# Heads' splits moved into earlier pair steps, and the split projection re-spread over the last step, in a decoder layer

## The chip, the core and the metric

One core of a Trainium2 chip runs the whole program. The metric is the device time of one execution in microseconds (us), the median of several runs.

## What is computed

One decoder layer on 1024 tokens of width 1024, in float32: pre-norm, stick-breaking attention with 16 heads of 64 and a 4-head cross-attention into 256 memory tokens, one output projection over the 1280 head columns, and a SwiGLU feed-forward network. Cut to what matters here:

```python
def stick_breaking_mixer(h, w_in):
    q, k, v, xq = split_cols(h @ w_in, [D_MODEL, D_MODEL, D_MODEL, X_WIDTH])
    ...
    z = einsum('bhqd,bhkd->bhqk', qi, k) * SCALE
    log_fail = where(past, log_sigmoid(-z), 0.0)
    after = cumsum(log_fail, axis=3, reverse=True) - log_fail
    a = where(past, exp(log_sigmoid(z) + after), 0.0)
    return einsum('bhqk,bhkd->bhqd', a, v)

x = x + concatenate([mix, cross], axis=-1) @ w_out[i]
x = x + swiglu(rms_norm(x, ffn_norm[i]), w_gate[i], w_up[i], w_down[i])
```

## The kernel before, in words

**Split products.** TensorE multiplies fp32r operands. Every float32 operand is split in two: ScalarE copies it to an fp32r tile (the high part), and VectorE or GpSimd subtracts that from the source (the low part). A product is then three: high by high, high by low, low by high. Each matmul has a 128 x 128 stationary part and up to 512 columns.

**Pair steps.** The 16 heads are worked in 8 pairs (`PAIRS`), one step each, 0 to 7; `pe_step`, `act_step` and `dve_step` (lines 401, 489, 596) are the queues of one step, written out by hand. A step has 12 slots (`NU`, `UNITS`), one for each tile of scores: a block of 128 queries by 128 to 512 keys, for two heads. In a slot u TensorE transposes the weights of tile u (line 378), computes in even slots the scores of tiles u+2 and u+3 (line 368; tiles 12 and 13 are 0 and 1 of the next pair), does a piece of the next pair's projection of q, k, v (`pe_part`, line 340, 12 products), and in odd slots the products with the values for tiles u-1 and u (line 394). ScalarE makes the two sigmoids of a tile (`act_fail` line 454, `act_succ` line 460), the high part of the transposed weights (`act_high`, line 468), copies heads out of PSUM (`act_low_rows`, lines 479 and 480) in slots 2, 4, 8 and at the end, converts the next weights (line 435) and evacuates projections (line 442). VectorE scans the fail sigmoids (`dve_scan`, lines 554 and 559), multiplies (`dve_weights`, line 567, with a small copy on line 573), and makes the low parts (`dve_low` line 580, `dve_evac_half` line 539, `dve_w` line 530). GpSimd adds the heads' two parts (`pool_heads`, line 587). A step ends with eight transposes of the next pair's v (`pe_v`, line 351), their high part by ScalarE (`act_v`, line 447) and low part by VectorE (`dve_v`, line 544). In `dve_open` VectorE runs the scans and the multiply of the next pair's tile 1, then `dve_v`. The transposes of the next pair's slot 0 write the same PSUM banks and wait for `dve_v`; in steps before the last, six products of `pe_part` stand ahead of them.

**Loop and peeled steps.** Steps 0 to 5 run in a hardware loop of `LOOPS` = 3 passes of two steps; step 6 (`PAIRS - 2`) and step 7 (`last=True`) are written behind it on each engine.

**The output projection.** Its 1280 rows are 10 blocks of 128 (`OC`): blocks 0 to 7 are the head pairs, 8 and 9 the cross-attention. A split item is ("w", k, n), columns half n of block k of w_out, or ("o", k, half), tokens half `half` of block k of the heads. `act_split` (line 881) makes its high part, `split_low` (line 887) its low part: GpSimd for the first ten w items, VectorE for the others. The raw w_out blocks come by DMA on the SP queue into four slots of `wo_raw`, each reloaded when the low part of the item four before it is done (line 1794). Seven o items (`EX`: (o, k, 0) for k = 0 to 5 and (o, 0, 1)) have their high part in a place of their own, `ex_h`, and are moved by DMA after step 6 (line 1783). `PRE` are the items split during step 6, `SPLITS` those of step 7, with `SPLIT_RATE` of them per slot on ScalarE and `DVE_RATE` of the o items on VectorE; `LATER` and `SECOND` follow.

**Step 7** has no next pair, and its slots are filled with the projection instead (`pe_project`, line 1068): tiles i = 0 to 7 of 128 tokens by 512 columns, each 6 blocks by 3 = 18 products. `FILL` says which tile, or which half of its blocks (`LOWER`, `UPPER`, 9 products), stands in which slot, and `FILLED` after which slot ScalarE evacuates a tile (`act_part`, line 1083). Tiles 0 to 6 use one PSUM bank in turn, tile 7 (`ALONE`) another. Tiles 8 to 15 (blocks 8, 9, 6, 7 for the same columns) follow step 7. A slot with 9 products is called thin here, one with 18 thick.

```python
FILL = {0: [(0, LOWER)], 1: [(0, UPPER)], 2: [(1, LOWER)], 3: [(1, UPPER)], 4: [(2, None)], 5: [(3, LOWER)],
        6: [(3, UPPER)], 7: [(4, None)], 8: [(5, LOWER)], 9: [(5, UPPER)], 10: [(6, None)], 11: [(7, None)]}
```

Of the kernel before, what the change touches and what calls it, by code (L numbers as in the profile page):

```python
# [19 lines left out]
def trunk(nc, x, mem, norms, w_mem_kv, w_out, w_gate, w_up, w_down, sb_w_in, out):  # L20
# [35 lines left out]
    with ExitStack() as ctx:  # L56
# [344 lines left out]
        def pe_step(pe, s, par, last=False):  # L401
            for u in range(NU):
                if u:
                    pe_transposes(pe, s, u)
                if u % 2 == 0:
                    for ahead in (u + 2, u + 3):
                        if ahead < NU:
                            pe_scores(pe, s, ahead, par)
                        elif not last:
                            pe_scores(pe, s + 1, ahead - NU, 1 - par)  # L410
                if not last and u == 0:
                    pe_part(pe, s + 1, 1 - par, 0, 0, 2)
                    pe_transposes(pe, s, u)
                    pe_part(pe, s + 1, 1 - par, 0, 2, 4)
                elif not last:
                    pe_part(pe, s + 1, 1 - par, u // 2, 4 * (u % 2), 4 * (u % 2) + 4)
                else:
                    if u == 0:
                        pe_transposes(pe, s, u)
                    for i, some in FILL.get(u, ()):  # L420
                        pe_project(pe, i, some=some)
                if u % 2:
                    pe_values(pe, s, u, par)
            if not last:
                pe_v(pe, s + 1, 1 - par, 1 + TUSE * s + NU)
# [63 lines left out]
        def act_step(act, s, par, last=False):  # L489
            side = iter(SPLITS) if last else None  # L490
            for u in range(NU):
# [4 lines left out]
                act_high(act, s, u)  # L496
                if isinstance(s, int) and s == PAIRS - 2:
                    for i in PRE_AT.get(u, ()):
                        act_split(act, i)
# [17 lines left out]
                if u % 2:  # L517
                    act.wait_ge(s_pj, W0 + 6 * (s + 1) + u // 2 + 1)
                    act_evac_half(act, s + 1, u // 2, 1 - par)
            if not last:  # L520
                act_v(act, 1 - par, 1 + TUSE * s + NU)
# [66 lines left out]

        def dve_open(dve, s, par):

            dve_scan(dve, s, 1, 0)
            dve_scan(dve, s, 1, 1)
            dve_weights(dve, s, 1)
            dve_v(dve, par, TUSE * s)

        def dve_step(dve, s, par, last=False):
            side = iter([i for i in SPLITS if LOW[i][0] == 1])
            for u in range(NU):
# [10 lines left out]
                if nxt and u:  # L609
                    dve_weights(dve, *nxt)  # L610
                if isinstance(s, int) and s == PAIRS - 2:
                    for i in PRE_AT.get(u, ()):
                        if LOW[i][0] == 1:
                            split_low(dve, i)
                if last:
                    for _ in range(DVE_RATE[u]):
                        split_low(dve, next(side))
            if not last:
                dve_open(dve, s + 1, 1 - par)

# [77 lines left out]

        PRE_AT = {1: [EX[0]], 4: [EX[1]], 5: [EX[2]], 8: [EX[3]], 9: [EX[4]],
                  10: [("w", 0, 0), ("w", 1, 0), EX[5]], 11: [("w", 2, 0), ("w", 3, 0), EX[6]]}  # L700
        PRE = [i for u in sorted(PRE_AT) for i in PRE_AT[u]]
        SPLITS = [("w", k, 0) for k in range(4, EARLY)] + [("o", k, 1) for k in range(1, EARLY)]
        SPLITS += [i for k in LATE_ORDER for i in (("w", k, 0), ("o", k, 0))]
# [5 lines left out]
        for i in PRE + SPLITS + LATER + SECOND:  # L709
# [3 lines left out]
        W_ORDER = [i for i in PRE + SPLITS + SECOND if i[0] == "w"]  # L713
        SPLIT_RATE = (2, 1, 1, 1, 1, 1, 1, 1, 2, 2, 2, 0)
        DVE_RATE = (0, 0, 1, 1, 1, 1, 1, 0, 1, 1, 1, 1)
        LOWER, UPPER = (0, 1, 2), (3, 4, 5)
        FILL = {0: [(0, LOWER)], 1: [(0, UPPER)], 2: [(1, LOWER)], 3: [(1, UPPER)], 4: [(2, None)], 5: [(3, LOWER)],
                6: [(3, UPPER)], 7: [(4, None)], 8: [(5, LOWER)], 9: [(5, UPPER)], 10: [(6, None)], 11: [(7, None)]}
        FILLED = {1: 0, 3: 1, 4: 2, 6: 3, 7: 4, 9: 5, 10: 6, 11: 7}
        assert sum(SPLIT_RATE) == len(SPLITS) and sum(DVE_RATE) == sum(i[0] == "o" for i in SPLITS)  # L720
# [1027 lines left out]
        block = ctx.enter_context(nc.Block())  # L1748
        LOOPS = (PAIRS - 2) // 2

        @block.sync
        def _(sp):
# [15 lines left out]
            with sp.Fori(0, LOOPS) as m:  # L1768
                for par in range(2):
                    for k in range(6):  # L1770
                        load_w(sp, 2 * m + par + 1, k)
            for k in range(6):
                load_w(sp, PAIRS - 1, k)

            sp.wait_ge(s_wl, W1)
            for N in range(2 * OC):
                if N == 2:
                    sp.wait_ge(s_pj, W1 - 2)
                if N == 8:
                    sp.wait_ge(s_pj, W1)  # L1780
                    sp.wait_ge(s_sh, HIGH[EX[-1]])
                    for i in EX:
# [33 lines left out]
        def _(pool):  # L1816
# [15 lines left out]
            with pool.Fori(0, LOOPS) as m:  # L1832
                for par in range(2):
                    for u in GROUP_END:
                        pool_heads(pool, 2 * m + par, u)
            for u in GROUP_END:
                if u == NU - 1:
# [36 lines left out]
        def _(act):  # L1874
# [66 lines left out]
            with act.Fori(0, LOOPS) as m:  # L1941
                for par in range(2):
                    act_step(act, 2 * m + par, par)
            act_step(act, PAIRS - 2, 0)
            act_step(act, PAIRS - 1, 1, last=True)
# [53 lines left out]
        def _(dve):  # L1999
# [72 lines left out]
            with dve.Fori(0, LOOPS) as m:  # L2072
                for par in range(2):
                    dve_step(dve, 2 * m + par, par)
            dve_step(dve, PAIRS - 2, 0)
            dve_step(dve, PAIRS - 1, 1, last=True)
# [54 lines left out]
        def _(pe):  # L2131
# [62 lines left out]
            with pe.Fori(0, LOOPS) as m:  # L2194
                for par in range(2):
                    pe_step(pe, 2 * m + par, par)
            pe_step(pe, PAIRS - 2, 0)
            pe_step(pe, PAIRS - 1, 1, last=True)
# [37 lines left out]
```

## Time and profile before

| | |
|---|---|
| median of 3 runs | 1351.06 us (1350.65 to 1351.36) |
| profiled execution | 1350.92 us, its span 1349.1 us |
| granted TensorE clock, mean | 0.997 |
| TensorE (PE) busy | 1324.6 us, 98% |
| VectorE (DVE) busy | 1039.4 us, 77% |
| ScalarE (ACT) busy | 685.5 us, 51% |
| GpSimd (POOL) busy | 419.5 us, 31% |

Times are microseconds from the start of the span. PE is TensorE, DVE VectorE, ACT ScalarE, POOL GpSimd. L378 is line 378 of the listing. The steps 0 to 7 lie between 131 and 620 us, some 60 us each. What stands in brackets behind an instruction is the idle time of its engine just before it, and whose result ended it. A TensorE matmul is drawn up to its modelled end, so that neighbours overlap. A row with "x2" holds two instructions that follow each other.

### The profile page before, as it was taken

How to read it: one execution, taken by the hardware profiler on the slowest of the kernel's cores; microseconds unless marked ns; L12 is line 12 of the kernel's file. 1: busy time of each engine (PE TensorE's matmuls, PEld its weight loads, DVE VectorE, ACT ScalarE, POOL GpSimd, SP SyncE). 2: the span in 40 equal slices, each digit the busy share in tenths (PEclk: the TensorE clock that was granted, in tenths of full speed). 3: DMA queues.
4: the chain of work that ended last, by engine and by line, in shares of the span. 5: the costliest groups of instructions: out<-in, count | busy, mean ns of one | idle time of the engine just before them, and what ended most of it. 6: DMA issues, size and time to landing. Idle time of an engine off the chain costs nothing.

```text
span 1349.1 us, 20596 instructions
## 1 busy us (share of the span) xinstructions
PE 1324.6 (98%) x6854; PEld 1090.2 (81%) x6854; DVE 1039.4 (77%) x1222; ACT 685.5 (51%) x1202; POOL 419.5 (31%) x309
## 2 busy tenths in 40 slices
PE   7999999999999999999999999999999999999999
PEld 4877888888888887778888788888888888888887
DVE  6677889897988989985348877878777687877866
ACT  6667666666676666773245334333333334334341
POOL 1000000000000000313014955648465474654731
PEclk9999999999999999999999999999999999999999
DMA  6100101001000101303301221211212112121103
GB/s 249 32 24 17 32 25 32 26 21 31 23 23 24 38 16 48 102 17 121 98 17 49 69 67 50 64 55 39 70 39 71 61 39 70 31 71 56 52 32 125
DMA packets 91477, 71.76 MB, mean 53 GB/s; under 512 B 4256, under 2 KB 75936, under 8 KB 91424
## 3 DMA queue, kind: packets, MB, share of 16 engines
q1 hardware_dynamic: 91424, 71.07, 16.9%
q8 instruction: 31, 0.51, 0.2%
q14 instruction: 22, 0.18, 0.0%
HBM read 65.03 MB, written 4.19 MB: 51 GB/s over the span
## 4 chain that ended last, share of the span: by engine, by line
PE 91%; DVE 3%; ACT 2%; POOL 2%; issue 1%; DMA 1%; SPq 0%; ACTq 0%; DVEq 0%; POOLq 0%
PE ps L1362 28%; PE ps L340 17%; PE ps L1537 14%; PE ps L1068 7%; PE ps L394 5%; PE ps L378 5%; PE ps L368 4%; PE ps L309 3%; PE ps L1592 2%; PE ps L1147 1%; PE ps L848 1%; PE ps L788 1%; POOL f L1215 1%; DVE succ L567 1%; PE ps L991 1%
## 5 line engine op out<-in xcount | busy, mean ns | idle before, releaser
L1547 DVE TENSOR_TENSOR x<-ps,x 128x2048 f32<-128x2048 f32 x70 | 160.2, 2289 | 93.4 <-PE ps L1537 93.4
L587 POOL TENSOR_TENSOR o_t<-o_t,pv_low 128x256 f32 x24 | 22.7, 944 | 470.6 <-ACT o_t L480 470.6
L1330 DVE TENSOR_TENSOR part_l<-part_x,part_h 128x512 fp32r<-128x512 f32 x140 | 141.6, 1035 | 26.5 <-POOL part_x L1308 17.8
L1525 POOL TENSOR_TENSOR bl<-bx_B,bh 128x512 fp32r<-128x512 f32 x70 | 91.6, 1310 | 196.0 <-ACT bh L1521 196.0
L340 PE MATMUL ps<-hh,w_h 128*128 128x512 f32 x336 | 140.5, 418 | 0.0
L468 ACT ACTIVATE a_h<-ps 128x256 fp32r<-128x256 f32 (+2 forms) x96 | 78.0, 812 | 121.3 <-PE ps L378 120.6
L340 PE MATMUL ps<-hh,w_l 128*128 128x512 f32 x336 | 132.0, 393 | 0.0
L340 PE MATMUL ps<-hl,w_h 128*128 128x512 f32 x336 | 131.4, 391 | 0.0
L1362 PE MATMUL ps<-ft_h,part_h 128*128 128x512 f32 x320 | 124.5, 389 | 0.0
L1362 PE MATMUL ps<-ft_l,part_h 128*128 128x512 f32 x320 | 124.5, 389 | 0.0
L1362 PE MATMUL ps<-ft_h,part_l 128*128 128x512 f32 x320 | 124.5, 389 | 0.0
L580 DVE TENSOR_TENSOR a_l<-ps,a_h 128x256 fp32r<-128x256 f32 (+2 forms) x96 | 91.5, 953 | 38.4 <-ACT a_h L468 38.2
L1373 ACT ACTIVATE kept<-ps 128x512 f32<-128x512 f32 x60 | 35.7, 595 | 162.5 <-PE ps L1362 162.4
L1537 PE MATMUL ps<-bh,ah 128*128 128x512 f32 x280 | 108.9, 389 | 0.0
L1537 PE MATMUL ps<-bl,ah 128*128 128x512 f32 x280 | 108.9, 389 | 0.0
L554 DVE TENSOR_TENSOR_SCAN fail<-fail,own 128x129 f32<-128x129 f32 (+3 forms) x128 | 104.7, 845 | 0.0
L1362 PE MATMUL ps<-f_h,part_h 128*128 128x512 f32 x240 | 94.3, 393 | 2.4 <-DVE part_l L1330 2.4
L1521 ACT ACTIVATE bh<-bx_B 128x512 fp32r<-128x512 f32 x70 | 44.2, 631 | 101.8 <-PE ps L1537 99.3
L567 DVE TENSOR_TENSOR succ<-fail,succ 128x256 f32<-128x256 f32 (+2 forms) x96 | 94.4, 983 | 0.3
L1323 ACT ACTIVATE part_h<-part_x 128x512 fp32r<-128x512 f32 x140 | 83.0, 621 | 22.2 <-POOL part_x L1297 14.6
L1362 PE MATMUL ps<-f_l,part_h 128*128 128x512 f32 x240 | 94.0, 392 | 0.0
L1362 PE MATMUL ps<-f_h,part_l 128*128 128x512 f32 x240 | 93.9, 391 | 0.0
(286 smaller groups left out, 3413.6 us busy)
## 6 DMA issues: line engine op xcount, KB each, us to landing
w_raw<-in_sb_w_in SPq DMA_DIRECT2D x52, 256.0 KB, 2.8
bx_B<-in_w_down SPq DMA_DIRECT2D x44, 256.0 KB, 3.1
part_x<-in_w_gate SPq DMA_DIRECT2D x40, 256.0 KB, 2.9
part_x<-in_w_up SPq DMA_DIRECT2D x40, 256.0 KB, 2.9
wo_raw<-in_w_out SPq DMA_DIRECT2D x20, 256.0 KB, 2.9
x_in<-in_x SPq DMA_DIRECT2D x8, 512.0 KB, 7.3
x<-in_x SPq DMA_DIRECT2D x16, 256.0 KB, 5.3
out<-x SPq DMA_DIRECT2D x16, 256.0 KB, 2.0
```

What stands on the lines that cost most here:

```text
L340: mm = pe.matmul(j_ps[:, 0], w[:, kc // 4, kc % 4], h[:, kc, half * BANK:(half + 1) * BANK], start=(kc == 0 and i == 0), stop=(kc == KC - ...
L468: act.activation(a_h[:, :, 0:w // P, col * P:(col + 1) * P], t_ps[:, :, 0:w].rearrange("p h (j q) -> p h j q", q=P), ACT.Copy).then_inc(s_ ...
L554: dve.tensor_tensor_scan(back, back, own[:, BANK - w:BANK + 1][:, ::-1], 0.0, ALU.mult, ALU.max).then_inc(s_scan, 1)
L567: done = dve.tensor_tensor(g, f[:, :, 1:w + 1], g, ALU.mult)
L580: dve.tensor_tensor(a_l[:, :, 0:w // P, c], t_ps[:, :, 0:w].rearrange("p h (j q) -> p h j q", q=P), a_h[:, :, 0:w // P, c].bitcast(F32), A ...
L1068: mm = pe.matmul(out_bank(i), o[:, t % 4 * P:t % 4 * P + P], w[k][:, :], start=(at_ == 0 and j == 0), stop=(at_ == len(order) - 1 and j == 2))
L1323: act.activation(part_h[p][:, :, :].rearrange(flat), part_x[m][p][:, :, :].rearrange(flat), ACT.Copy).then_inc(s_fh, 1)
L1330: dve.tensor_tensor(part_l[m][p][:, :, :].rearrange(flat), part_x[m][p][:, :, :].rearrange(flat), part_h[p][:, :, :].rearrange(flat).bitca ...
L1362: mm = pe.matmul(product_bank(m, p), w[:, k], g[:, k], start=(p in (0, 1, 3) and k == 0 and i == 0), stop=(k == 3 and i == 2), skip_group_ ...
L1525: pool.tensor_tensor(bl[(par + k) % 2][:, :], bx[B_OPS[k]][:, :], bh[(par + k) % 2][:, :].bitcast(F32), ALU.subtract).then_inc(s_bw, 1)
L1537: mm = pe.matmul(ps[:, t], g[:, t * P:(t + 1) * P], w[:, :], start=(k in (0, 4, 5) and i == 0), stop=(i == 2), skip_group_check=True)
L1547: dve.tensor_tensor(o, ps[:, 0:4], o, ALU.add).then_inc(s_x2, 1)
```

## The change

Steps 4 and 5 are taken out of the loop: it is cut to two passes (`LOOPS` = 2, steps 0 to 3), and steps 4, 5 and 6 stand behind it. The seven `EX` items are split in slot 5 of steps 4, 5, 6 and in slot 11 of the same steps (two in step 4); VectorE's part of the latter stands in `dve_open`, between the multiply of tile 1 and `dve_v`. The w items 0 and 1 stay in slot 10 of step 6 and 2 and 3 in slot 11, behind (o, 5, 0); 4 and 5 move from step 7 to the end of step 6 (`PRE_END`, ahead of `act_v` on ScalarE, ahead of the last `pool_heads` of the step on GpSimd). In step 7 block 0 of tile 0 is multiplied ahead of the transposes of slot 0; slots 0 to 5 and 10, 11 are thin and 6 to 9 thick (before, 4, 7, 10 and 11 were thick). The rates of the splits change with it. The diff, with the repeated edits of the loops cut:

```diff
--- before.py
+++ after.py
@@ -416,6 +416,7 @@
                     pe_part(pe, s + 1, 1 - par, u // 2, 4 * (u % 2), 4 * (u % 2) + 4)
                 else:
                     if u == 0:
+                        pe_project(pe, 0, some=(0,))
                         pe_transposes(pe, s, u)
                     for i, some in FILL.get(u, ()):
                         pe_project(pe, i, some=some)
@@ -494,8 +495,8 @@
                 if u == 0:
                     act_fail(act, s, 2)
                 act_high(act, s, u)
-                if isinstance(s, int) and s == PAIRS - 2:
-                    for i in PRE_AT.get(u, ()):
+                if isinstance(s, int):
+                    for i in PRE_AT.get((s, u), ()):
                         act_split(act, i)
                 if last:
                     for _ in range(SPLIT_RATE[u] // 2):
@@ -517,6 +518,9 @@
                 if u % 2:
                     act.wait_ge(s_pj, W0 + 6 * (s + 1) + u // 2 + 1)
                     act_evac_half(act, s + 1, u // 2, 1 - par)
+            if isinstance(s, int) and s == PAIRS - 2:
+                for i in PRE_END:
+                    act_split(act, i)
             if not last:
                 act_v(act, 1 - par, 1 + TUSE * s + NU)
             act_low_rows(act, s, NU - 1)
@@ -586,12 +590,18 @@
             both = heads_at(s, g, slice(0, P))
             pool.tensor_tensor(both, both, pv_low[:, :], ALU.add).then_inc(s_o, 1)
 
-        def dve_open(dve, s, par):
+        def dve_open(dve, s, par, between=()):
 
             dve_scan(dve, s, 1, 0)
             dve_scan(dve, s, 1, 1)
             dve_weights(dve, s, 1)
+            for i in between:
+                split_low(dve, i)
             dve_v(dve, par, TUSE * s)
+
+        def early_halves(s, u):
+
+            return [i for i in PRE_AT.get((s, u), ()) if i[0] == "o"] if isinstance(s, int) else []
 
         def dve_step(dve, s, par, last=False):
             side = iter([i for i in SPLITS if LOW[i][0] == 1])
@@ -608,15 +618,14 @@
                 dve_low(dve, s, u)
                 if nxt and u:
                     dve_weights(dve, *nxt)
-                if isinstance(s, int) and s == PAIRS - 2:
-                    for i in PRE_AT.get(u, ()):
-                        if LOW[i][0] == 1:
-                            split_low(dve, i)
+                if u < NU - 1:
+                    for i in early_halves(s, u):
+                        split_low(dve, i)
                 if last:
                     for _ in range(DVE_RATE[u]):
                         split_low(dve, next(side))
             if not last:
-                dve_open(dve, s + 1, 1 - par)
+                dve_open(dve, s + 1, 1 - par, early_halves(s, NU - 1))
 
         s_last = sem("last_tile_weights_done")
         s_m = [sem(f"mem{t}_loaded") for t in range(MT)]
@@ -696,10 +705,14 @@
         LATE_ORDER = (8, 9, 6, 7)
 
 
-        PRE_AT = {1: [EX[0]], 4: [EX[1]], 5: [EX[2]], 8: [EX[3]], 9: [EX[4]],
-                  10: [("w", 0, 0), ("w", 1, 0), EX[5]], 11: [("w", 2, 0), ("w", 3, 0), EX[6]]}
-        PRE = [i for u in sorted(PRE_AT) for i in PRE_AT[u]]
-        SPLITS = [("w", k, 0) for k in range(4, EARLY)] + [("o", k, 1) for k in range(1, EARLY)]
+        PEELED = PAIRS - 4
+        PRE_AT = {(PEELED, 5): [("o", 0, 0)], (PEELED, NU - 1): [("o", 1, 0), ("o", 0, 1)],
+                  (PEELED + 1, 5): [("o", 2, 0)], (PEELED + 1, NU - 1): [("o", 3, 0)],
+                  (PEELED + 2, 5): [("o", 4, 0)], (PEELED + 2, NU - 2): [("w", 0, 0), ("w", 1, 0)],
+                  (PEELED + 2, NU - 1): [("o", 5, 0), ("w", 2, 0), ("w", 3, 0)]}
+        PRE_END = [("w", 4, 0), ("w", 5, 0)]
+        PRE = [i for at_ in sorted(PRE_AT) for i in PRE_AT[at_]] + PRE_END
+        SPLITS = [("o", k, 1) for k in range(1, EARLY)]
         SPLITS += [i for k in LATE_ORDER for i in (("w", k, 0), ("o", k, 0))]
         LATER = [("o", k, 1) for k in LATE_ORDER]
         SECOND = [("w", k, 1) for k in range(OC)]
@@ -711,12 +724,12 @@
             made[e] += 1
             LOW[i] = (e, made[e])
         W_ORDER = [i for i in PRE + SPLITS + SECOND if i[0] == "w"]
-        SPLIT_RATE = (2, 1, 1, 1, 1, 1, 1, 1, 2, 2, 2, 0)
-        DVE_RATE = (0, 0, 1, 1, 1, 1, 1, 0, 1, 1, 1, 1)
+        SPLIT_RATE = (1, 1, 1, 1, 1, 1, 1, 1, 1, 2, 2, 0)
+        DVE_RATE = (0, 1, 1, 1, 1, 1, 0, 0, 0, 0, 3, 1)
         LOWER, UPPER = (0, 1, 2), (3, 4, 5)
-        FILL = {0: [(0, LOWER)], 1: [(0, UPPER)], 2: [(1, LOWER)], 3: [(1, UPPER)], 4: [(2, None)], 5: [(3, LOWER)],
-                6: [(3, UPPER)], 7: [(4, None)], 8: [(5, LOWER)], 9: [(5, UPPER)], 10: [(6, None)], 11: [(7, None)]}
-        FILLED = {1: 0, 3: 1, 4: 2, 6: 3, 7: 4, 9: 5, 10: 6, 11: 7}
+        FILL = {0: [(0, (1, 2))], 1: [(0, UPPER)], 2: [(1, LOWER)], 3: [(1, UPPER)], 4: [(2, LOWER)], 5: [(2, UPPER)],
+                6: [(3, None)], 7: [(4, None)], 8: [(5, None)], 9: [(6, None)], 10: [(7, LOWER)], 11: [(7, UPPER)]}
+        FILLED = {1: 0, 3: 1, 5: 2, 6: 3, 7: 4, 8: 5, 9: 6, 11: 7}
         assert sum(SPLIT_RATE) == len(SPLITS) and sum(DVE_RATE) == sum(i[0] == "o" for i in SPLITS)
         ALONE = 7
 
@@ -1746,7 +1759,7 @@
         FLOOPS = (FC - 3) // 2
         assert FLOOPS * 2 + 3 == FC
         block = ctx.enter_context(nc.Block())
-        LOOPS = (PAIRS - 2) // 2
+        LOOPS = (PAIRS - 4) // 2
 
         @block.sync
         def _(sp):
@@ -1769,8 +1782,9 @@
                 for par in range(2):
                     for k in range(6):
                         load_w(sp, 2 * m + par + 1, k)
-            for k in range(6):
-                load_w(sp, PAIRS - 1, k)
+            for s in range(PEELED + 1, PAIRS):
+                for k in range(6):
+                    load_w(sp, s, k)
 
             sp.wait_ge(s_wl, W1)
             for N in range(2 * OC):
@@ -1778,7 +1792,7 @@
                     sp.wait_ge(s_pj, W1 - 2)
                 if N == 8:
                     sp.wait_ge(s_pj, W1)
-                    sp.wait_ge(s_sh, HIGH[EX[-1]])
+                    sp.wait_ge(s_sh, max(HIGH[i] for i in EX))
                     for i in EX:
                         sp.dma_start(o_h[i[1]][i[2]][:, :].bitcast(F32), ex_h[i][:, :].bitcast(F32)).then_inc(s_mvd, 16)
                 if N == OC + 4:
@@ -1833,6 +1847,9 @@
                 for par in range(2):
                     for u in GROUP_END:
                         pool_heads(pool, 2 * m + par, u)
+            for s in range(PEELED, PAIRS - 2):
+                for u in GROUP_END:
+                    pool_heads(pool, s, u)
             for u in GROUP_END:
                 if u == NU - 1:
                     for i in PRE:
@@ -1941,7 +1958,8 @@
             with act.Fori(0, LOOPS) as m:
                 for par in range(2):
                     act_step(act, 2 * m + par, par)
-            act_step(act, PAIRS - 2, 0)
+            for s in range(PEELED, PAIRS - 1):
+                act_step(act, s, s % 2)
             act_step(act, PAIRS - 1, 1, last=True)
             for i in range(FILLED[NU - 1], NT):
                 act_part(act, i)
...
@@ -2194,7 +2213,8 @@
             with pe.Fori(0, LOOPS) as m:
                 for par in range(2):
                     pe_step(pe, 2 * m + par, par)
-            pe_step(pe, PAIRS - 2, 0)
+            for s in range(PEELED, PAIRS - 1):
+                pe_step(pe, s, s % 2)
             pe_step(pe, PAIRS - 1, 1, last=True)
             for i in range(FILLED[NU - 1] + 1, 2 * NT):
                 pe_project(pe, i)
```

## Rows read from the trace of the kernel before

**Rows 1.** The page, part 4: the chain of work that ended last, by engine

```profile
PE 91%; DVE 3%; ACT 2%; POOL 2%; issue 1%; DMA 1%; SPq 0%; ACTq 0%; DVEq 0%; POOLq 0%
```

**Rows 2.** Timeline, TensorE: start us, us, engine, line, operation, tiles, count; value transposes open steps

```profile
432.94 1.03 PE L351 MATMUL ps<-ident,v_t 128*128 128x128 f32 x8
...
493.13 1.03 PE L351 MATMUL ps<-ident,v_t 128*128 128x128 f32 x8
...
555.23 1.03 PE L351 MATMUL ps<-ident,v_t 128*128 128x128 f32 x8
```

**Rows 3.** Waits, TensorE, 480 to 660: who waited, for whom, us, times, longest

```profile
PE ps L378 <- DVE succ L567: 1.2, 3, 0.6
...
PE ps L378 <- DVE fail L573: 0.7, 1, 0.7
```

**Rows 4.** Timeline, TensorE, three of those waits (in brackets: idle before, releaser)

```profile
528.17 1.09 PE L378 MATMUL ps<-ident,succ 128*128 128x128 f32 x8 [0.38 <-DVE succ L567]
...
558.85 0.41 PE L378 MATMUL ps<-ident,succ 128*128 128x128 f32 x2 [1.17 <-DVE v_s L544]
...
564.41 0.51 PE L1068 MATMUL ps<-wo_h,ex_h 128*128 128x512 f32 x1 [0.93 <-POOL wo_l L887]
```

**Rows 5.** Timeline, TensorE and VectorE, slots 9 to 11 of step 7

```profile
606.43 0.38 PE L394 MATMUL ps<-a_h,v_s 128*128 128x256 f32 x1 [0.91 <-DVE a_l L580]
...
608.36 0.84 PE L378 MATMUL ps<-ident,succ 128*128 128x128 f32 x6
...
611.66 1.79 DVE L567 TENSOR_TENSOR succ<-fail,succ 128x1024 f32<-128x1024 f32 x1
...
613.51 1.09 PE L378 MATMUL ps<-ident,succ 128*128 128x128 f32 x8
...
618.32 0.39 PE L1068 MATMUL ps<-wo_h,o_l 128*128 128x512 f32 x1
```

**Rows 6.** Timeline, VectorE: slot 3 of step 5, the opens of steps 5 and 6

```profile
450.30 0.41 DVE L567 TENSOR_TENSOR succ<-fail,succ 128x256 f32<-128x256 f32 x1
...
495.26 1.23 DVE L544 TENSOR_TENSOR v_s<-ps,v_s 128x1024 fp32r<-128x1024 f32 x1 [2.08 <-ACT v_s L447]
...
551.83 1.21 DVE L580 TENSOR_TENSOR a_l<-ps,a_h 128x1024 fp32r<-128x1024 f32 x1
552.96 0.99 DVE L567 TENSOR_TENSOR succ<-fail,succ 128x256 f32<-128x256 f32 x1
553.88 1.78 DVE L887 TENSOR_TENSOR o_l<-o_t,ex_h 128x512 fp32r<-128x512 f32 x1
555.58 1.26 DVE L554 TENSOR_TENSOR_SCAN fail<-fail,own 128x257 f32<-128x257 f32 x2
556.88 0.69 DVE L567 TENSOR_TENSOR succ<-fail,succ 128x512 f32<-128x512 f32 x1
557.49 1.22 DVE L544 TENSOR_TENSOR v_s<-ps,v_s 128x1024 fp32r<-128x1024 f32 x1
```

**Rows 7.** Timeline, GpSimd, low parts of w_out, and VectorE beside the third

```profile
552.38 1.29 POOL L887 TENSOR_TENSOR wo_l<-wo_raw,wo_h 128x512 fp32r<-128x512 f32 x1 [1.68 <-ACT wo_h L881]
...
553.63 1.47 POOL L887 TENSOR_TENSOR wo_l<-wo_raw,wo_h 128x512 fp32r<-128x512 f32 x1
...
560.65 1.82 POOL L887 TENSOR_TENSOR wo_l<-wo_raw,wo_h 128x512 fp32r<-128x512 f32 x1 [0.88 <-ACT wo_h L881]
...
561.29 1.99 DVE L554 TENSOR_TENSOR_SCAN fail<-fail,own 128x385 f32<-128x385 f32 x1
```

**Rows 8.** Timeline, VectorE and TensorE, slots 6 and 7 of step 5

```profile
464.97 1.22 DVE L567 TENSOR_TENSOR succ<-fail,succ 128x1024 f32<-128x1024 f32 x1
...
466.64 1.04 PE L378 MATMUL ps<-ident,succ 128*128 128x128 f32 x8
```

**Rows 9.** Timeline, ScalarE: high parts of w_out 0, 1; copy of the values

```profile
546.49 1.15 ACT L881 ACTIVATE wo_h<-wo_raw 128x512 fp32r<-128x512 f32 x2
...
556.30 1.03 ACT L447 ACTIVATE v_s<-ps 128x1024 fp32r<-128x1024 f32 x1 [1.50 <-PE ps L351]
```

More of the change, by code:

```diff
@@ L2074, in _ @@
                     dve_step(dve, 2 * m + par, par)
-            dve_step(dve, PAIRS - 2, 0)
+            for s in range(PEELED, PAIRS - 1):
+                dve_step(dve, s, s % 2)
             dve_step(dve, PAIRS - 1, 1, last=True)
@@ L2196, in _ @@
                     pe_step(pe, 2 * m + par, par)
-            pe_step(pe, PAIRS - 2, 0)
+            for s in range(PEELED, PAIRS - 1):
+                pe_step(pe, s, s % 2)
             pe_step(pe, PAIRS - 1, 1, last=True)
```

## The prediction

> **What bounds the kernel now.** The chain of waits first: TensorE's own work is 91% of the span, no other engine over 3% [rows 1]. So a copy taken off VectorE or ScalarE gives nothing by itself; only a hole in TensorE's queue can be closed. The eight value transposes, which end each pair step, are a clock for that. From one to the next step 5 takes 60.19 us and step 6, the one that holds the eleven `PRE` splits, 62.10 [rows 2]: 1.91 us are lost there. The waits of TensorE in steps 6 and 7 name the holders: weights not multiplied (`dve_weights`), in step 6 three times, in step 7 once behind the copy of line 573 [rows 3]; the value parts of step 7 (`dve_v`) and the low part of w_out block 5, which GpSimd makes late [rows 4]; and one `dve_low` [rows 5]. The idle time in brackets is some 0.16 us short of what is lost, since the drawn length of a 512-column product (0.39) is longer than the step from one to the next: from the transposes at 613.51 to the last of 18 products at 618.32 it is 4.8 us, some 0.8 of them transposes, so a product costs 0.23.
>
> **VectorE and GpSimd exclude each other.** In slot 3 of step 5 a multiply of 256 columns takes 0.41 us; at 552.96 the same one takes 0.99, while GpSimd is in a low part from 552.38 to 553.67 [rows 6, 7]: it began when that ended. GpSimd's next low part, at 553.63, takes 1.47, because it first let VectorE's multiply end at 553.95; and VectorE's split at 553.88 takes 1.78 where 0.6 to 0.7 is its own, because it waited until 555.0. Likewise the scan of 385 columns at 561.29: 1.99 beside a low part. They take turns, and each turn costs VectorE 1.0 us. Operations with a PSUM input (`dve_low`, `dve_v`) keep their length: 1.21 and 1.22 in the same stretch [rows 6]. The Trainium skill, GPSIMD Engine Reference, section Key points, says that GpSimd shares its SBUF interfaces with VectorE and contends with instructions that have two SBUF inputs; these rows agree and add the price. It speaks against this change, which queues four low parts at the end of step 6 instead of two; without it my sum would be 3.2 us lower (first rival).
>
> **The sum, part by part (minus is faster).**
>
> (a) *Slot 5 of steps 4, 5, 6 gets a split.* VectorE is in one unbroken run there up to the multiply for tile 7, which ends at 464.97 + 1.22 = 466.19; TensorE takes it up at 466.64 [rows 8]. The split adds 0.6 (553.88 to 555.58, less the turn), so it ends at 466.79 and TensorE, 0.05 behind it, comes 0.2 late. In step 6 before, with splits in slots 4 and 5, the same place was held for 0.38 [rows 4], which fits. VectorE catches up before slot 10. Three times: **+0.6** (0 to +1.2). ScalarE's copy in the slot delays only `act_fail` for tile 7, which VectorE needs after the split.
>
> (b) *Slots 1, 4, 8, 9, 10 of step 6 lose theirs.* Of the 1.91 us, what w_out blocks 0 and 1 cause in slot 10 stays (GpSimd's turn in front of the multiply for tile 11: of the three waits, 1.2 in all [rows 3], the longest 0.56 to 0.6 and the one of 0.38 [rows 4], 0.23 is left, 0.4 with the 0.16); the rest goes: **-1.5** (-1.9 to -1.0).
>
> (c) *Slots 11 of steps 4 and 5.* VectorE has 2.08 us idle before the value part (495.26) [rows 6]; two splits take 1.2 in step 4, one 0.6 in step 5. ScalarE makes two copies in 1.15 [rows 9] ahead of the copy of v_t, which by my estimate is still done before the value transposes need it. **0**; without that cover it would be the 0.6 or 1.2 itself. The SP queue is not moved there.
>
> (d) *The end of step 6.* ScalarE: the split of (o, 5, 0) now comes ahead of blocks 2 and 3, so GpSimd starts block 2 0.5 later (552.9); the copies of blocks 4 and 5 fit in ScalarE's 1.50 idle before the value copy [rows 9]. Their raws are loaded once the low parts of 0 and 1 are done, in time. GpSimd then has blocks 2, 3, 4, 5 and its head addition without a gap, and VectorE has the multiply for tile 0, two scans, the multiply for tile 1 and the split before `dve_v`. Taking turns, in the times of the old trace: first multiply 554.05 to 554.45, scans from 555.45 and 557.1, multiply from 558.8, after the head addition the split from 559.95, value part 560.5 to 561.75. Before, it ran from 557.49 and ended at 558.71 [rows 6], and the transposes stood at 558.85 [rows 4]. So these come 2.95 later. Three products of tile 0 now run ahead of them: 0.7 off. **+2.25** (-0.95 if no turn is taken: TensorE was ready at 558.85 - 1.17 = 557.7, with the three products at 558.4, and the value part at 558.5).
>
> (e) *Blocks 4 and 5 are ready early.* The wait of 0.93 at 564.41 [rows 4], and a small one on block 4: **-1.2**. Nothing is late next: both low parts end before the late transposes.
>
> (f) *Slots 1 to 5 of step 7* are all thin now (9 products), with five splits on VectorE. VectorE's turns with blocks 4 and 5 are over by then. I set it at **0**: one wait more for a multiply against one less for the evacuation of tile 2. Bounds: -0.8, and five times 0.6 = +3.0 if each split reaches TensorE.
>
> (g) *Slots 6 to 9 are thick* (18 products, 4.1 us). The waits in slots 8 and 9, 0.7 [rows 3] and 0.91 [rows 5], each with 0.16, go: VectorE has two scans, `dve_low` and a multiply a slot, each of some 1.2 as in [rows 6, 8], together 4.9; TensorE has 4.1, the transposes' 0.8 and scores or values of 1 to 2. **-1.9** (-1.9 to -0.9).
>
> (h) *Slots 10 and 11 are thin.* In slot 10 nothing covers the round of transposes, ScalarE's high copy, `dve_low`, multiply. It took from 608.36 to 613.45 (611.66 + 1.79, with one GpSimd turn in it) [rows 5]; TensorE, with 18 products, stood at 613.51 almost without loss. Now it has 9, 2.05 us less, and the round is as long: +2.05. In slot 11 three splits precede the last `dve_low`, which then ends 3.4 after the transposes (transposes, ScalarE's copy and `dve_low` took from 608.36 to 611.66), where TensorE is done after 2.05 + 0.85: +0.5. Less what it lost before, **+2.4** (+1.4 to +2.6).
>
> Queues: SP issues the raws of blocks 4 to 9 as early as GpSimd frees a slot, the seven moves of `ex_h` after the same end of step 6; none is on a path. GpSimd's head addition of step 6 comes about 1 us later, and ScalarE's next rows (slot 2 of step 7) need it much later. The code of two more steps lies outside the loop; the step lengths in and out of it agree but for the splits, so 0. What follows step 7 shifts as a whole.
>
> Sum: 0.6 - 1.5 + 0 + 2.25 - 1.2 + 0 - 1.9 + 2.4 = **+0.65**. Against the profiled execution's 1350.92 (span 1349.1) that is 1351.6, and the median of the runs, 1351.06, is 0.14 above it. **Forecast 1351.5 us**: the hole is moved rather than closed. About 0.2% (2.7 us) is what a measurement of this kernel can tell from no change: below 1348.4 is faster, above 1353.8 slower.
>
> **Rivals.**
>
> 1. *The turns hardly cost at the end of step 6*: blocks 4 and 5 come after the value part, or VectorE gets in first. Then (d) is -0.95 instead of +2.25 and the time is 1351.5 - 3.2 = 1348.3, a little lower with (a) at 0. For it: GpSimd was idle 1.68 between blocks 1 and 2 [rows 7], so there is air, and a late raw would push block 5 back. Against: every such pair in the rows takes turns.
>
> 2. *Slower: the splits of slots 1 to 5 in step 7 reach TensorE.* Thin slots give it 2 us less work than thick ones; if VectorE's run is the longer in each, the five splits stand on the path: +3.0 instead of 0, 1354.5 us. It decides where VectorE has no idle time before `dve_low` in these slots. For it: a slot with 9 products already waited on VectorE (606.43 [rows 5]). Against: five splits stood in slots 2 to 6 before, and the transposes of these slots wait for no multiply [rows 3].
>
> 3. *The loop part differs* (steps 4, 5 cost more than 0.4): part of the range, no case of its own.
>
> **How the numbers follow.** Forecast 0.65 (1349.5 to 1353.3), first rival 0.22, second 0.13. Nearly all of the first lies below the bound of 0.2%, and little of the forecast does: faster 0.22; slower 0.13 and a little of the forecast's top: 0.15; same 0.63. The range holds both rivals' nearer parts and the bounds of (d) and (f): 1347.9 to 1354.3.
>
> **What would show it.** Value transposes at the ends of steps 4 and 5 60.2 to 60.5 apart; step 6 about 60.8. VectorE's scans and multiply at the end of step 6 each 1.0 longer, and TensorE waiting for `dve_v` 3 us instead of 1.17: if that wait is below 1, (d) fails and the time is under 1349. No wait on `wo_l`. The waits in slots 8 and 9 gone, one of 2 us before the transposes of slot 11. Several waits of 0.5 in slots 1 to 5 would be the second rival. A new wait in the projection after step 7, or on a raw of w_out, would prove the sum incomplete.

## The result, and the profile after

| | before | changed |
|---|---|---|
| median of 22 runs each, on the same chips | 1350.04 us (1348.71 to 1351.83) | 1352.31 us (1351.14 to 1354.05) |
| ratio | | 1.0017 (95% interval 1.0012 to 1.0023), +2.3 us |
| the profiled execution | 1350.92 us, span 1349.1 | 1352.67 us, span 1350.9 |

The kernel is slower by 0.17%, within the bound of 0.2% that the prediction called no change; the time lies inside its range. The median before, 1351.06 when three runs were known, is 1350.04 with 22: so the change costs 2.3 us, where 0.65 was forecast, and the time itself comes out only 0.8 us above the forecast of 1351.5.

Starts differ from execution to execution: over the first 31 us TensorE was granted 0.94 of its clock in the profile before and 1.00 in the one after, and the pair steps begin 1.4 us earlier after. So the traces are compared from the value transposes that end step 0 (192.16 before, 190.73 after) to the last value product of step 7 (620.34 and 622.11): **428.18 us before, 431.38 after, +3.20**. What follows step 7 is alike: 728.8 us from there to the end of either span.

The value transposes of the changed kernel that end steps 3 to 6 (the window of the first row ended before the last of the eight):

```profile
371.33 0.93 PE L351 MATMUL ps<-ident,v_t 128*128 128x128 f32 x7
...
431.76 1.04 PE L351 MATMUL ps<-ident,v_t 128*128 128x128 f32 x8
...
492.22 1.04 PE L351 MATMUL ps<-ident,v_t 128*128 128x128 f32 x8
...
553.18 1.03 PE L351 MATMUL ps<-ident,v_t 128*128 128x128 f32 x8
```

Step 4 took 60.20 before (372.74 to 432.94), step 5 60.19 and step 6 62.10 [rows 2]; now they take 60.43, 60.46 and 60.96. Up to here the change has won 0.6 us. Then the waits of TensorE from 480 to 660 us (who waits, for whom, us, times, longest):

```profile
PE ps L378 <- DVE v_s L548: 3.3, 1, 3.3
PE ps L378 <- DVE succ L571: 2.2, 2, 2.0
PE ps L394 <- DVE a_l L584: 0.6, 2, 0.3
```

The wait on the low part of w_out [rows 4] is gone and so are those of slots 8 and 9 [rows 3, 5]. One of 3.3 us on the value part and one of 2.0 on a multiply have come. The first, on VectorE and GpSimd at the end of step 6, beside [rows 6, 7]:

```profile
550.90 1.52 DVE L571 TENSOR_TENSOR succ<-fail,succ 128x256 f32<-128x256 f32 x1
552.34 3.42 DVE L558 TENSOR_TENSOR_SCAN fail<-fail,own 128x257 f32<-128x257 f32 x2
555.79 1.59 DVE L571 TENSOR_TENSOR succ<-fail,succ 128x512 f32<-128x512 f32 x1
557.31 1.21 DVE L900 TENSOR_TENSOR o_l<-o_t,ex_h 128x512 fp32r<-128x512 f32 x1
558.44 1.21 DVE L548 TENSOR_TENSOR v_s<-ps,v_s 128x1024 fp32r<-128x1024 f32 x1
...
550.84 6.00 POOL L900 TENSOR_TENSOR wo_l<-wo_raw,wo_h 128x512 fp32r<-128x512 f32 x4 [2.19 <-ACT wo_h L894]
556.97 0.99 POOL L591 TENSOR_TENSOR om_t<-om_t,pv_low 128x256 f32<-128x256 f32 x1
```

GpSimd makes four low parts without a gap, 550.84 to 556.84, 1.5 each, where the shortest of [rows 7] is 1.29. The two scans, 1.26 together before, take 3.42; the multiply of 256 columns 1.52 instead of its own 0.41, that of 512 columns 1.59 instead of 0.69; the split, 0.68 long in kernel b below, takes 1.21 beside the head addition of 556.97. `dve_v` keeps its 1.21 and begins 3.15 us after its input was ready (ScalarE's copy ended at 555.29). In TensorE's queue:

```profile
556.14 0.40 PE L1081 MATMUL ps<-wo_h,o_l 128*128 128x512 f32 x1
559.80 0.66 PE L378 MATMUL ps<-ident,succ 128*128 128x128 f32 x2 [3.26 <-DVE v_s L548]
...
561.11 0.63 PE L1081 MATMUL ps<-wo_h,o_l 128*128 128x512 f32 x1
561.54 0.63 PE L1081 MATMUL ps<-wo_h,ex_h 128*128 128x512 f32 x1
...
565.62 0.39 PE L1081 MATMUL ps<-wo_h,o_l 128*128 128x512 f32 x1
```

TensorE issued its three early products by 556.4 and waited until 559.80. Behind that wait the products follow each other in **0.43 us instead of 0.23** until 565.4. The granted clock of these stretches (columns: the stretch, its length, busy time of PE, PEld, DVE, ACT and POOL with counts, granted clock, DMA share, GB/s):

```profile
560.00:566.00 6.00, 6.00 (x19) 4.84 (x19) 3.60 (x5) 3.69 (x6) 0.00 (x0) 0.55 0.38 125
566.00:572.00 6.00, 6.00 (x46) 4.96 (x45) 5.81 (x7) 4.86 (x11) 1.03 (x1) 1.00 0.01 1
```

0.55 means that it ran at 1.2 GHz for nearly all of the stretch from 560 to 566, and at 2.4 GHz again from 566 on. The prediction had no such term, though the kernel before shows such a fall in the feed-forward part, behind a wait of 2.36 us (rows of the kernel before):

```profile
751.11 0.80 PE L1362 MATMUL ps<-f_h,part_h 128*128 128x512 f32 x1 [2.36 <-DVE part_l L1330]
...
745.00:750.00 5.00, 3.76 (x17) 2.79 (x15) 2.51 (x2) 1.15 (x3) 5.00 (x3) 1.00 0.03 5
750.00:755.00 5.00, 3.89 (x10) 3.15 (x11) 5.00 (x5) 0.52 (x2) 3.69 (x3) 0.66 0.66 204
```

The mean granted clock is 0.66 in the stretch behind it and 1.00 in the one before. At last slots 10 and 11, beside [rows 5]:

```profile
611.63 1.06 PE L378 MATMUL ps<-ident,succ 128*128 128x128 f32 x8
...
614.93 1.77 DVE L571 TENSOR_TENSOR succ<-fail,succ 128x1024 f32<-128x1024 f32 x1
616.62 1.28 DVE L900 TENSOR_TENSOR o_l<-o_t,o_h 128x512 fp32r<-128x512 f32 x2
...
616.75 1.09 PE L378 MATMUL ps<-ident,succ 128*128 128x128 f32 x8 [2.00 <-DVE succ L571]
```

The round from the transposes at 611.63 to the multiply's end at 616.70 is 5.1 us long as before, and TensorE, with 9 products, waits 2.0 of it.

### The profile page after: what moved, and what is told of

The parts are those of the page before. It is cut to its first block, busy times and chain, and to the rows that moved or that the text cites. A ratio compares the mean times of both kernels' runs of the same rounds, so it can differ in the third digit from the quotient of the medians.

```text
span 1350.9 us, 20269 instructions
## 1 busy us (share of the span) xinstructions
PE 1326.4 (98%) x6854; PEld 1092.2 (81%) x6854; DVE 1042.3 (77%) x1222; ACT 685.5 (51%) x1202; POOL 421.7 (31%) x309
## 4 chain that ended last, share of the span: by engine, by line
PE 90%; DVE 4%; ACT 2%; POOL 2%; issue 1%; DMA 1%; SPq 0%; DVEq 0%; POOLq 0%; ACTq 0%
PE ps L1375 28%; PE ps L340 16%; PE ps L1550 14%; PE ps L1081 7%; PE ps L394 5%; PE ps L378 5%; PE ps L368 4%; PE ps L309 3%; PE ps L1605 2%; PE ps L1160 1%; DVE succ L571 1%; PE ps L861 1%; PE ps L801 1%; POOL f L1228 1%; PE ps L1004 1%
## 5 line engine op out<-in xcount | busy, mean ns | idle before, releaser
L591 POOL TENSOR_TENSOR o_t<-o_t,pv_low 128x256 f32 (+1 forms) x24 | 23.4, 975 | 468.8 <-ACT o_t L481 468.8
L558 DVE TENSOR_TENSOR_SCAN fail<-fail,own 128x129 f32<-128x129 f32 (+3 forms) x128 | 108.5, 875 | 0.0
```

Of the source, the lines that this page charges most:

```text
L558: dve.tensor_tensor_scan(back, back, own[:, BANK - w:BANK + 1][:, ::-1], 0.0, ALU.mult, ALU.max).then_inc(s_scan, 1)
```

## The experiments

Ratios are against the kernel before, in runs on the same chip, with 95% intervals. "Length" is the stretch defined above, from the end of step 0 to the last value product, in the one profiled execution. The last column counts the timed runs whose mean granted clock, over the whole span, was 0.997 or less; the falls at the start and near 750 us, which all these kernels can have, are in it.

| kernel | ratio | length, us | clock in steps 4 to 7 fell behind | runs at 0.997 or less |
|---|---|---|---|---|
| before | 1 | 428.18 | none | 14 of 81 |
| changed | 1.0017 (1.0012 to 1.0023) | 431.38 | wait of 3.3 | 18 of 22 |
| changed, profiled again | | 430.37 | wait of 2.0 | |
| a: hole filled | 1.0014 (1.0006 to 1.0023) | 430.26 | wait of 2.0 | 9 of 12 |
| b: blocks 4, 5 back | 0.9996 (0.9987 to 1.0005) | 428.21 | none | 1 of 11 |
| c: old thick slots | 1.0011 (1.0002 to 1.0019) | 428.25 | none | 8 of 12 |
| d: low parts 4, 5 tiny | 0.9992 (0.9983 to 1.0001) | 427.69 | wait of 2.0 | 5 of 11 |
| e: value part first | 0.9999 (0.9990 to 1.0008) | 427.26 | none | 9 of 11 |
| f: early splits in slots 3, 4 | 1.0013 (1.0004 to 1.0022) | 431.70 | both | 10 of 11 |
| g: c, e and f | 0.9973 (0.9964 to 0.9983) | 425.38 | none | 1 of 10 |
| i: g, thick slots 8 to 11 | 0.9982 (0.9973 to 0.9992) | 425.67 | none | 2 of 11 |
| j: before, early block 0 alone | 0.9998 (0.9989 to 1.0007) | 428.15 | none | 1 of 11 |

**a. The hole filled with idle products**

```diff
                     if u == 0:
+                        wait_split(pe, ("w", 0, 0))
+                        wait_split(pe, ("o", 0, 0))
+                        for _ in range(14):
+                            pe.matmul(out_bank(0), ex_h["o", 0, 0][:, 0:P], wo_h[0][:, :], start=True, stop=True)
                         pe_project(pe, 0, some=(0,))
```

> The changed kernel with 14 products put in front of the three of tile 0 that precede the first transposes of step 7; their result is overwritten, so they only keep TensorE busy in the hole. They take 14 x 0.23 = 3.2 us of the 3.4 us hole. Theory 1 (the hole makes the granted clock fall for some 5.5 us, which costs 2.6 us beyond the hole): the value part still ends at the same place, TensorE's wait for it is under 0.4 us, the products behind it stay 0.23 apart and the time is 2 to 3 us below the changed kernel's, level with the kernel before (ratio 0.999 to 1.0005). Theory 2 (the slow products at 560 to 565 have another cause, for instance the seven moves by DMA at that time): they stay 0.43 apart, ratio 1.0017 as for the changed kernel.

The waits and the clock, behind it the stretch of slots 10 and 11:

```profile
PE ps L378 <- DVE succ L575: 2.5, 3, 2.0
...
560.00:566.00 6.00, 5.99 (x31) 4.62 (x30) 4.99 (x7) 3.62 (x6) 0.00 (x0) 1.00 0.70 246
616.00:621.00 5.00, 4.50 (x18) 3.73 (x19) 4.08 (x6) 1.02 (x1) 0.00 (x0) 0.69 0.15 52
```

The wait for the value part is gone and the clock stays at 1.00 from 560 to 566, while the DMA engines are busier (0.70) than in the changed kernel's slow stretch (0.38): theory 2 falls for that place. But the clock now fell behind the wait of 2.0 us, to 0.69 between 616 and 621. The length is 1.1 us less than in the changed kernel's profile, not 2 to 3, and the ratio 1.0014: the expectation missed, since filling one hole left the other. That the filling kept the clock up is not shown by this one profile: in h it stayed up behind the open hole as well.

**h. The changed kernel again**

> The changed kernel itself, profiled once more, for the clock: whether the granted clock falls to about half behind the same waits again. If the fall depends only on the length of the wait, it falls at 560 us, behind the wait of 3.3 us, as before; if it depends on more than that, it may fall behind the wait of 2.0 us in slot 10 or not at all, and the time is then 1 to 3 us less than with it.

```profile
560.84 0.41 PE L378 MATMUL ps<-ident,succ 128*128 128x128 f32 x2 [3.27 <-DVE v_s L548]
...
561.32 0.40 PE L1081 MATMUL ps<-wo_l,ex_h 128*128 128x512 f32 x1
561.55 0.40 PE L1081 MATMUL ps<-wo_h,o_l 128*128 128x512 f32 x1
...
617.88 0.63 PE L1081 MATMUL ps<-wo_l,o_h 128*128 128x512 f32 x1
618.30 0.63 PE L1081 MATMUL ps<-wo_h,o_l 128*128 128x512 f32 x1
```

The same wait, 3.27 us, and this time products 0.23 apart behind it; 0.43 apart in slot 11 instead. So the fall is not tied to the length of one wait. The length of the stretch is 1.0 us less, as expected, but the whole run, 1352.65 us, is no shorter: its start ran at 0.94. Over all profiles the fall came behind 2 of the 4 waits of 3.3 us, and behind 4 of the 7 of 2.0 us, and nowhere else in steps 4 to 7. At 560 us it cost 2.1 us (559.80 to the values of slot 3 at 574.75 took 14.95; here 560.84 to 573.66, 12.82), in slot 11 some 1.0 (the transposes at 615.67 to the last value product 6.35, in the first profile, without a fall, 5.36). Without it, the three profiles with the change's order (changed, h, a) come to 429.3, 429.4 and 429.3: **+1.1 us is what the order itself costs**. The timed runs agree: three of a stood at a clock of 1.000 and took 1349.9 us on average, the 14 of the kernel before at 1.000 in the same rounds 1348.9.

The table's last column shows how common the falls are. Of the kernels with a wait of 3.3 or 2.0 us in step 7, five have two thirds or more of their runs at 0.997 or less and d has 5 of 11; of the four with neither wait, at most a fifth. The profile of the kernel before has both of the shared falls and stands at 0.997; at 0.996 or less there are 10 of the 22 runs of the changed kernel and none of the 81 before. The exception is b, which keeps the wait of 2.0 us and has 1 of 11. So a long wait raises the chance of a fall; what else decides stays open.

**b. Blocks 4 and 5 in step 7 again**

```diff
-        PRE_END = [("w", 4, 0), ("w", 5, 0)]
-        SPLITS = [("o", k, 1) for k in range(1, EARLY)]
+        PRE_END = []
+        SPLITS = [("w", 4, 0), ("w", 5, 0)] + [("o", k, 1) for k in range(1, EARLY)]
-        SPLIT_RATE = (1, 1, 1, 1, 1, 1, 1, 1, 1, 2, 2, 0)
+        SPLIT_RATE = (2, 2, 1, 1, 1, 1, 1, 1, 1, 2, 2, 0)
```

> The changed kernel with w_out blocks 4 and 5 split in slot 0 of step 7 again, as before the change (one part undone). Theory 1 (four GpSimd low parts in turn with VectorE make the value part late): two turns fewer, so the value part ends 2 us or more earlier, TensorE's wait for it is below 1 us, the clock stays at full speed; the wait on block 5 of about 1 us returns. Sum against the changed kernel: -2.3 (hole) - 2.6 (clock) + 1.1 = -3.8, ratio to the kernel before about 0.9989. Theory 3 (the loss is in the thin slots 10 and 11 and in slot 5 of the earlier steps): nothing changes, ratio 1.0017.

```profile
PE ps L1081 <- POOL wo_l L900: 1.3, 2, 0.9
PE ps L378 <- DVE v_s L548: 0.8, 1, 0.8
```

The hole shrinks from 3.3 to 0.8 and two waits on blocks 4 and 5 come back, 1.3 in all: net 1.1 us under the changed order with the clock up, 3.2 under its profile. In time it is the level of the kernel before; the 0.9989 of theory 1 lies in the interval, the 1.0017 of theory 3 does not.

**d. The low parts of blocks 4 and 5 without their work**

```diff
+            if i in PRE_END:
+                low, src, high = low[:, 0:8], src[:, 0:8], high[:, 0:8]
             eng.tensor_tensor(low, src, high.bitcast(F32), ALU.subtract).then_inc(s_sl[e], 1)
...
-                for j, (o, w) in enumerate(((high, wo_h), (high, wo_l), (o_l[k][t // 4], wo_h))):
+                low_w = wo_h if n == 0 and k in (4, 5) else wo_l
+                for j, (o, w) in enumerate(((high, wo_h), (high, low_w), (o_l[k][t // 4], wo_h))):
```

> The changed kernel in which GpSimd's low parts of w_out blocks 4 and 5 (left columns half) are 8 columns wide instead of 512, and TensorE takes the high part in their place, so the low part of these two blocks is left out of the product; the number of products, copies and semaphores is the same. Theory 1: two turns of 1.0 us fall away in front of the value part, the hole is 1.3 us instead of 3.3, the clock stays: -2.0 - 2.6 = -4.6 us, ratio to the kernel before about 0.9983. If VectorE is not held by GpSimd's work but by the order of ScalarE's copies, nothing changes: 1.0017.

```profile
553.49 2.36 DVE L558 TENSOR_TENSOR_SCAN fail<-fail,own 128x257 f32<-128x257 f32 x2
555.89 0.69 DVE L571 TENSOR_TENSOR succ<-fail,succ 128x512 f32<-128x512 f32 x1
556.50 0.68 DVE L902 TENSOR_TENSOR o_l<-o_t,ex_h 128x512 fp32r<-128x512 f32 x1
...
551.99 3.86 POOL L902 TENSOR_TENSOR wo_l<-wo_raw,wo_h 128x512 fp32r<-128x512 f32 x4 [2.19 <-ACT wo_h L894]
...
PE ps L378 <- DVE v_s L548: 0.8, 1, 0.8
```

This kernel leaves the low parts of blocks 4 and 5 out of the product. All order and semaphores are as in the change, only GpSimd's four low parts take 3.86 us instead of 6.00, and the hole is 0.8 instead of 3.3. The 2.5 us are 1.06 in the scans, 0.90 in the multiply (the two turns, 1.0 each) and 0.53 in the split, which no longer runs beside the head addition: the term that the expected 1.3 lacked. So VectorE was held by GpSimd's work. The ratio fell by 0.0025, not 0.0034. In the profile the clock fell behind the wait of 2.0; the four timed runs at a clock of 0.999 took 1347.8 to 1348.1 us, close to the 0.9983 expected.

**c. The old places of the thick slots**

```diff
-        FILL = {... 4: [(2, LOWER)], 5: [(2, UPPER)], 6: [(3, None)], 7: [(4, None)], 8: [(5, None)], 9: [(6, None)],
-                10: [(7, LOWER)], 11: [(7, UPPER)]}
+        FILL = {... 4: [(2, None)], 5: [(3, LOWER)], 6: [(3, UPPER)], 7: [(4, None)], 8: [(5, LOWER)], 9: [(5, UPPER)],
+                10: [(6, None)], 11: [(7, None)]}
-        FILLED = {1: 0, 3: 1, 5: 2, 6: 3, 7: 4, 8: 5, 9: 6, 11: 7}
+        FILLED = {1: 0, 3: 1, 4: 2, 6: 3, 7: 4, 9: 5, 10: 6, 11: 7}
```

> The changed kernel with the old places of thick and thin slots (4, 7, 10 and 11 thick; 8 and 9 thin), the three early products kept. Theory 1: the hole and the slow clock stay; the wait of 2.0 us before the last tile's transposes and the 0.3 behind it go, waits of 0.7 to 1.1 in slots 8 and 9 return: net 0 to -1 us, ratio 1.0010 to 1.0017. Theory 3 (the thin slots 10 and 11 are the loss): -2 us or more, ratio at or below 1.0003.

```profile
PE ps L378 <- DVE v_s L548: 3.3, 1, 3.3
PE ps L378 <- DVE succ L571: 1.2, 3, 0.7
```

The hole is unchanged, the 2.0 is gone, 0.7 is back behind slot 8 (one of the three) and 0.4 in slot 9. Its length is 1.1 us less than the changed order's 429.3. Its profile has the hole of 3.3 us, and no fall of the clock behind it nor in slot 10; in 8 of its 12 timed runs the mean clock was low all the same. The ratio is what theory 1 expected.

**e. The value part first**

```diff
+            if isinstance(s, int) and s == PAIRS - 1:
+                dve_v(dve, par, TUSE * s)
             dve_weights(dve, s, 1)
             for i in between:
                 split_low(dve, i)
-            dve_v(dve, par, TUSE * s)
+            if not (isinstance(s, int) and s == PAIRS - 1):
+                dve_v(dve, par, TUSE * s)
```

> The changed kernel with one move: at the opening of step 7 VectorE makes the low part of the values ahead of the multiply for tile 1 and the split of (o, 5, 0) instead of behind them; all GpSimd low parts stay where the change has them. Theory 1 (the hole is VectorE's queue in front of that value part, lengthened by the turns): two VectorE operations and up to two turns come behind it, so it ends about 2.6 us earlier, TensorE waits for it under 1 us, and the step from the first value transposes to the last value product is 2.5 us shorter where the clock stays up, more than that against a changed kernel whose clock fell: ratio to the kernel before about 0.998 to 0.9988. If the multiply of tile 1 becomes late instead, a new wait before the second transposes of step 7 gives most of it back (ratio 1.000 or more).

```profile
552.51 3.42 DVE L558 TENSOR_TENSOR_SCAN fail<-fail,own 128x257 f32<-128x257 f32 x2
555.85 1.19 DVE L548 TENSOR_TENSOR v_s<-ps,v_s 128x1024 fp32r<-128x1024 f32 x1
556.97 0.67 DVE L571 TENSOR_TENSOR succ<-fail,succ 128x512 f32<-128x512 f32 x1
...
PE ps L378 <- DVE v_s L548: 0.5, 1, 0.5
PE ps L378 <- DVE a_l L584: 0.3, 1, 0.3
```

`dve_v` begins 2.50 us after the value transposes (553.35) instead of 5.26, TensorE waits 0.5 for it, and the multiply behind it costs no wait; a new one of 0.3 comes before the second transposes. The length is 2.0 us under 429.3. The timed runs gained 0.0018 and stayed above the expected 0.9988. The wait of 2.0 in slot 10 is still there, and the clocks of the timed runs fit a fall there: nine of eleven stood at 0.997 and took 1350.1 us on average, the other two, at 0.998 and 1.000, 1348.3 and 1347.9. The place of the fall in those nine is not shown; the one profile is the run at 1.000.

**f. The early splits where VectorE is idle**

```diff
-                    for i in PRE_AT.get((s, u), ()):
+                    for i in PRE_AT.get((s, u + 2 if u == 3 else u), ()) if u != 5 else ():
                         act_split(act, i)
...
-                if u < NU - 1:
-                    for i in early_halves(s, u):
+                if u < NU - 1 and u != 5:
+                    for i in early_halves(s, 5 if u == 4 else u):
```

> The changed kernel with the splits of slot 5 in steps 4, 5 and 6 moved: ScalarE's part to slot 3, where it had idle time, VectorE's part to slot 4, ahead of its idle time of 1.57 us before the scans of tile 6. If term (a) is right (no cover in slot 5), the steps 4 and 5 are 60.19 long again instead of 60.43 and 60.46, step 6 is 0.25 shorter too, and the sum is -0.75 us against the changed kernel, ratio about 1.0011. If the 0.25 comes from the straight code instead of the split, the steps keep 60.45.

```profile
431.43 1.04 PE L351 MATMUL ps<-ident,v_t 128*128 128x128 f32 x8
...
491.60 1.03 PE L351 MATMUL ps<-ident,v_t 128*128 128x128 f32 x8
...
552.26 1.03 PE L351 MATMUL ps<-ident,v_t 128*128 128x128 f32 x8
```

Steps 4 and 5 (from 371.26) are 60.17 each and step 6 is 60.66: some 0.3 us each comes back, 0.8 in all, so it was the split's place and not the code outside the loop. In time it is 0.0004, within its interval.

**g. c, e and f together**

> The two moves of e_v_first and f_low_in_slot4 together with the old places of thick and thin slots (as c_fill_old): -2.6, -0.75 and -0.6 us against the changed kernel with its clock up (which stands 0.6 above the kernel before), so 3.3 us below the kernel before, ratio 0.9976, and no wait of over 1 us in step 7 left for the clock to fall behind. If the three gains overlap, since VectorE's run bounds step 7 as a whole, it is 0.9985 or above.

```profile
PE ps L378 <- DVE succ L571: 1.4, 3, 0.7
...
PE ps L378 <- DVE v_s L548: 0.5, 1, 0.5
```

1346.30 us beside 1349.87 before: **0.9973, 3.6 us faster than the kernel before**, the best of all. The length is 3.9 us under the changed order's, and the three gave 3.9 one by one (2.0, 0.8, 1.1): the gains add up, and no wait of over 1 us is left in steps 6 and 7. That only 1 of 10 runs stood at a low clock goes with it.

**i. g with thick slots 8 to 11**

> The kernel g_all with the thick slots at 8, 9, 10 and 11 instead of 4, 7, 10 and 11. If the waits of 0.72 before the transposes of slot 9 and 0.36 before the value products there come only from the thin slots 8 and 9, they go, and so does the 0.25 behind the evacuation of tile 2: -1.5 us against g_all, ratio to the kernel before 0.9962. If VectorE's run bounds slots 4 to 7 as well, waits of 0.3 to 0.7 come up in slots 5 to 8 and the time is that of g_all (0.9973) or a little more.

```profile
586.02 1.09 PE L378 MATMUL ps<-ident,succ 128*128 128x128 f32 x8 [1.43 <-DVE succ L571]
```

The waits of slots 8 and 9 only move forward, and into one: 1.43 before the transposes of slot 7, where several of 0.3 to 0.7 were expected. The time is that of g or a little more, as the second half of the expectation said (the intervals overlap); the order of g stays.

**j. The early block of tile 0 alone, in the kernel before**

> The kernel before with one part of the change alone: block 0 of tile 0 ahead of the first transposes of step 7. The value part ends where it did, so TensorE's wait for it shrinks from 1.17 to 0.5 us and all behind it is 0.7 us earlier unless the waits on w_out block 5 grow by as much, since GpSimd's low part for it is no earlier: if they do, the gain is 0 and the ratio is 1.000; if they don't, 0.9995. Either way the clock stays up.

```profile
PE ps L1069 <- POOL wo_l L888: 1.4, 2, 0.9
...
PE ps L378 <- DVE v_s L545: 0.3, 1, 0.3
```

The wait on the value part fell from 1.17 to 0.3, the waits on the low parts of w_out grew from 0.9 to 1.4, and the length is that of the kernel before: what was won was lost again before the end of the step, as one half of the expectation said.

## Why the prediction was right

It held because its forecast was made of the places where TensorE waits, and nearly all of them came out. (a) 0.2 a step: 0.23 and 0.27 measured, and f gives them back. (b) and (a) together -0.9: -0.62, since step 6 became 1.14 shorter rather than 1.3. (c) 0: no wait at the ends of steps 4 and 5. (d) transposes 2.95 later from the value transposes: 559.80 - 553.18 = 6.62 instead of 3.62, 3.00; the mechanism, turns of 1.0 us, is shown by d, and the first rival (the turns cost little) falls. (e) the waits on blocks 4 and 5 are gone. (f) 0: in slots 1 to 5 one wait of 0.3, so the second rival (five splits on the path) falls. (g) both waits gone. (h) 2.0 and 0.3. The sum, +0.65, stands against +1.1 with the clock up: 0.3 of the rest lies in (a) and (b), some 0.15 in step 7.

What the sum left out is the **clock**, a fall behind the long waits: 2.1 us in the profile of the changed kernel, 1.0 in the second one. The profiles show it three times for the change's order (changed, h, a) and not in steps 4 to 7 of the kernel before, whose longest wait there is 1.17. That +1.1 becomes +2.3 in the timed runs fits with this: 18 of 22 stood at a mean clock of 0.997 or less and 10 at 0.996 or less, against 14 and none of the 81 of the kernel before. In which wait each of them fell was not measured. The step that failed is thus the end of (d) and (h), "so these come 2.95 later" and "+2.05": a wait of TensorE was priced at its length. The Trainium skill, TensorE: Matmul & The Clock Gate, Part 1, says that an idle array goes back to the slow clock; profiles changed, a, d, f and h agree, with products 0.43 apart, while b, c and e have the same waits and show no fall. The prediction had left that rule out.

That the forecast time is only 0.8 us off is in part luck. The change was 1.6 us dearer than forecast, and the median from which it was counted, 1351.06, was 1.0 above the one of 22 runs.

## What to carry to other kernels

Work moved to GpSimd under VectorE's critical queue is not free: count some 1 us, as here, for each GpSimd operation that VectorE's operations with two SBUF inputs must take turns with, and put what TensorE waits for in front of the others in VectorE's queue (here one line, 2 us). Price a wait of TensorE of 2 us or more above its length, by 1 to 2 us here for the slow products behind it, when the trace shows the granted clock falling behind others like it; in steps 4 to 7 no profile shows a fall behind a wait of 1.43 us or less. And give a split to the slot in which its engine is idle: in slots 3 and 4 it cost nothing, in slot 5 0.3 us a step.

## What was not expected of the hardware

In step 7 the granted clock fell behind waits of 2.0 us in 4 of 7 cases, and stayed up behind 3.3 us in 2 of 4, one of each with the same program. Products were slow for 5.4 us behind the hole of the changed kernel and for some 3 in slot 11 of f. It also fell in the first 31 us of several profiles (in the kernel before to 0.57 between 24 and 28 us, where the longest wait since 20 us is 1.22) and behind the wait near 750 us in the kernel before, and both places were at full speed in the profile of e: part of the spread of the timed runs. VectorE and GpSimd took turns at the end of step 6 in every profile of the changed order; `dve_v`, with its PSUM input, did not take part: in e it ran from 555.85 to 557.04 beside the last low part, which ended at 557.01, and took 1.19.
